# A decoder layer on eight cores: a head's query projection is moved between two steps of the attention loop, the score products alternate the two maps, and two small gate projections are put around the last head's product

## The chip, the cores and the metric

The kernel runs as one program on the 8 cores of one Trainium2 chip. The metric is the device time of the slowest core, in microseconds, as the median of several runs. Each core computes its own 128 tokens of the output and works alone: nothing is exchanged between cores.

## The reference

One decoder layer over x (1 x 1024 tokens x 1024). What matters here is the first part of it: differential attention with eight heads.

```python
proj = x @ w_in                       # q | k | v | rwkv columns | gates
q, k, v: 8 heads, two maps of 64 channels each for q and k, 128 for v
logits = q . k * 64**-0.5 + bias[rel]     (for each map c = 0, 1; causal)
p      = softmax(logits)
attn   = p[map 0] - lam * p[map 1]
o      = rms_norm(attn @ v) * (1 - lam_init)
...
rw_cols = rw_cols + shift_mu * (token_shift(rw_cols) - rw_cols)   # among them
rw_wd, rw_ad ("lora", 128 columns), rw_gd ("gate", 160 columns)
```

The recurrence (RWKV-7), cross attention and a SwiGLU FFN follow. The change touches none of them.

## The kernel before, in words

The program has three stages, each closed by a barrier of all engines: attention, recurrence, and the rest for the core's own tokens. The change lies in `attention_stage`.

**Products.** Every projection is an fp32 product made of three products of the parts "high" and "low" of both factors (L253, L254, L255). A weight tile (128 x 1024) is loaded by SyncE (L227), split by ScalarE into its high part (L234) and by VectorE into its low part (L240). `split.ready` makes TensorE wait for the low part, `split.used` tells that TensorE is done with an item. Three slots hold the parts.

**The loop over heads** (L471 to L480). TensorE runs, for head h, in this order:

- `score(h)` (L437): for each of two maps, two products 64 x 128 by 64 x 512 into PSUM banks 4, 5 (map 0) and 6, 7 (map 1). Map 0 reads SBUF partitions 0 to 63, map 1 partitions 64 to 127. A product in plain fp32 stands as two matmul records in the trace, so a head's four products are eight records.
- `turn_output(h - 1)` (L445): one 128 x 128 transpose of the head before, when VectorE has normed it (L648).
- `project(h + 1)`: the next head's keys, 48 matmuls of 512 columns into banks 0 and 1; then its queries, 24 matmuls of 128 columns into bank 2.
- `attend(h)`: eight transposes of the combined map into banks 3 and 4 (L451); then, as ScalarE has copied each half of them to SBUF (L545, `turned_out`), eight fp32 products with the values (L459), 16 records, into bank 2.

**The other engines, for head h.** VectorE adds mask and bias to both maps (L624, L625), takes the maxima (L628), combines the maps (L635, `combined`), makes the low part of the keys' weights of head h + 2 (L240), copies the next head's queries to SBUF (`take_queries`, L615, `q_out`), makes the next low part, and scales the head's output (L648). ScalarE stores the output of the head before (`store_output`, L522), runs the two exponentials (L533), copies the next keys (`take_keys`, L518, `k_out`), makes a high part (L234), copies the turned map (L545), makes another high part, and computes the norm's scale (L551 to L553).

**After the last head's scores** TensorE runs `low_rank()` in place of `project`: 48 matmuls of 512 columns for "lora", then two "gate" projections of 24 matmuls with 256 columns each, and then `attend(7)` and `turn_output(7)`. ScalarE ends with the store of the last output, a table load and a Tanh over "lora" (L554 to L557). Then the barrier; after it the first weights of the recurrence stage are loaded, split and used, and TensorE meanwhile has four matmuls (L904).

Of the kernel before, what the change touches and what calls it, by code (L numbers as in the profile page):

```python
# [21 lines left out]
P = 128  # L22
F32 = mybir.dt.float32
F32R = mybir.dt.float32r
ALU = mybir.AluOpType
ACT = mybir.ActivationFunctionType
# [4 lines left out]
S = 1024  # L31
OWN = S // CORES
OWN0 = S - OWN
# [224 lines left out]
def attention_stage(nc, m, d, lora):  # L258
    PS, cols, keep, xh, xl = m.PS, m.cols, m.keep, m.xh, m.xl
    GROUP = 4 * P  # L260
    with ExitStack() as ctx:
# [105 lines left out]
        def _(pe):  # L367
# [21 lines left out]
            def channels(n, out, tokens):  # L389

                wh, wl = split.parts(n)
                for k in range(KT):
                    last = product(nc, out, (wh[:, k], wl[:, k]), (xh[:, k, tokens], xl[:, k, tokens]), k == 0,
                                   k == KT - 1)
                return last
# [3 lines left out]
            pe.wait_ge(rel_in, 48)  # L399
            mm(PS[0:DA_HEADS, 4, 0:WIN], rel[:, :], pick[:, :], start=True, stop=True).then_inc(rel_mm, 1)  # L400

            def low_rank():

                split.ready(pe, at["lora"])
                pe.wait_ge(k_out, DA_HEADS)
                for half in range(2):
                    last = channels(at["lora"], PS[:, half, :], slice(half * HALF, (half + 1) * HALF))
                last.then_inc(split.used, 1)
                pe.wait_ge(exped, 2 * DA_HEADS)
                for j in range(2):  # L410
                    split.ready(pe, at["gate", j])
                    channels(at["gate", j], PS[:, 5 + j, 0:2 * P], slice(S - 2 * P, S)).then_inc(split.used, 1)

            def project(h):
                split.ready(pe, at["K", h])
                if h:
                    pe.wait_ge(k_out, h)
                for half in range(2):
                    last = channels(at["K", h], PS[:, half, :], slice(half * HALF, (half + 1) * HALF))
                last.then_inc(split.used, 1)  # L420
                split.ready(pe, at["Q", h])
                if h >= 2:
                    pe.wait_ge(out_stored, h - 1)
                channels(at["Q", h], PS[:, 2, 0:OWN], slice(OWN0, S)).then_inc(split.used, 1)

            def score(h):
                pe.wait_ge(k_out, h + 1)
                pe.wait_ge(q_out, h + 1)
                if h:
                    pe.wait_ge(exped, 2 * h)  # L430
                    pe.wait_ge(turned_out, 2 * h)
                else:
                    pe.wait_ge(bias_out, 4)
                for c in range(2):
                    rows = slice(DA_HD * c, DA_HD * c + DA_HD)
                    for half in range(2):
                        last = mm(PS[:, 4 + 2 * c + half, :], qT[rows, h % 2, :],  # L437
                                  kT[rows, h % 2, half * HALF:(half + 1) * HALF], start=True, stop=True)
                    last.then_inc(scores, 1)

            def turn_output(h):
                pe.wait_ge(out_normed, h + 1)
# [1 line left out]
                    pe.wait_ge(out_stored, h)  # L444
                turn(PS[:, 2, 2 * P:3 * P], onorm[:, :], m.c(C_IDENT)).then_inc(out_turned, 1)  # L445

            def attend(h):
                pe.wait_ge(combined, h + 1)
                for r in range(2):
                    for t in range(4):  # L450
                        last = turn(PS[:, 3 + r, t * P:(t + 1) * P], attn[:, (4 * r + t) * P:(4 * r + t + 1) * P],  # L451
                                    m.c(C_IDENT))
                    last.then_inc(turned, 1)
                for t in range(NT):
                    if t % 4 == 0:
                        pe.wait_ge(turned_out, 2 * h + t // 4 + 1)
                    if t == 0:
                        pe.wait_ge(q_out, min(h + 2, DA_HEADS))
                    last = mm(PS[:, 2, P:2 * P], attnT[:, t * P:(t + 1) * P], vtok[:, t, h * P:(h + 1) * P],  # L459
                              start=t == 0, stop=t == NT - 1)  # L460
                last.then_inc(out_mm, 1)

            project(0)
            pe.wait_ge(const_in, 16)
            pe.wait_ge(grid_in, 16)
            for h in range(DA_HEADS):
# [3 lines left out]
                    last.then_inc(flip_mm, 1)  # L470
            for h in range(DA_HEADS):  # L471
                score(h)
                if h:
                    turn_output(h - 1)
                if h + 1 < DA_HEADS:
                    project(h + 1)
                else:
                    low_rank()
                attend(h)
            turn_output(DA_HEADS - 1)  # L480

        @block.scalar
        def _(act):
# [19 lines left out]
            def shift_low_rank():  # L503

                act.wait_ge(cols_in, 16)
                split.wait_used(act, at["lora"])
                a.activation(lprev[:, 1:S], PS[:, 0:2, :].rearrange("p b n -> p (b n)")[:, 0:S - 1], ACT.Identity,
                             scale=m.col("mu_lora")).then_inc(lora_prev, 1)
                for j, name in enumerate(("mu_gate", "mu_gate2")):
                    split.wait_used(act, at["gate", j])  # L510
                    a.activation(gprev[:, j, :], PS[:, 5 + j, P - 1:2 * P - 1], ACT.Identity,
                                 scale=m.col(name)).then_inc(lora_prev, 1)

            def take_keys(h):
                split.wait_used(act, at["K", h])
# [9 lines left out]
            take_keys(0)  # L525
            split.hi(act, at["Q", 1])
            for h in range(DA_HEADS):
                if h:
                    store_output(h - 1)
                for c in range(2):  # L530
                    act.wait_ge(maxed, 2 * h + c + 1)
                    act.wait_ge(combined, h)
                    a.activation(prob[:, c, :], PS[:, 4 + 2 * c:6 + 2 * c, :].rearrange("p b n -> p (b n)"), ACT.Exp,  # L533
                                 bias=nmax[:, c:c + 1], accum_out=lsum[:, c:c + 1]).then_inc(exped, 1)
                if h + 1 < DA_HEADS:
                    take_keys(h + 1)
                if ahead("K", h + 2):
                    split.hi(act, ahead("K", h + 2))
                if h == DA_HEADS - 1:
                    shift_low_rank()  # L540
                for r in range(2):
                    act.wait_ge(turned, 2 * h + r + 1)
                    if h:
                        act.wait_ge(out_mm, h)
                    a.copy(attnT[:, r * HALF:(r + 1) * HALF], PS[:, 3 + r, :]).then_inc(turned_out, 1)  # L545
                if ahead("Q", h + 2):
                    split.hi(act, ahead("Q", h + 2))
                act.wait_ge(out_mm, h + 1)
                if h:
                    act.wait_ge(out_normed, h)  # L550
                chain.link(a.activation(squares[:, :], PS[:, 2, P:2 * P], ACT.Square, accum_out=ssq))  # L551
                chain.link(a.activation(lnv, ssq, ACT.Ln, bias=m.eps[:, 0:1], scale=1.0 / P))
                a.activation(rstd, lnv, ACT.Exp, scale=-0.5).then_inc(out_rstd, 1)  # L553
            store_output(DA_HEADS - 1)  # L554
            a.preload_act_table_set("sigmoid_and_others")
            act.wait_ge(lora_mixed, 1)
            a.activation(lora[0:LORA, :], lora[0:LORA, :], ACT.Tanh)  # L557

        @block.vector
        def _(dve):  # L560
# [37 lines left out]
            def mix_low_rank():  # L598

                dve.wait_ge(preset, 1)  # L600
                dve.wait_ge(keep_ready, 1)
                dve.wait_ge(lora_prev, 1)
                v.scalar_tensor_tensor(out=lora[:, :], in0=PS[:, 0:2, :].rearrange("p b n -> p (b n)"),
                                       scalar=m.kept("mu_lora"), in1=lprev[:, :], op0=ALU.mult,
                                       op1=ALU.add).then_inc(lora_mixed, 1)
                for j, name in enumerate(("mu_gate", "mu_gate2")):
                    dve.wait_ge(lora_prev, j + 2)
                    v.scalar_tensor_tensor(out=m.gate_lora[:, j, :], in0=PS[:, 5 + j, P:2 * P], scalar=m.kept(name),
                                           in1=gprev[:, j, :], op0=ALU.mult, op1=ALU.add).then_inc(lora_mixed, 1)

            def take_queries(h):
                split.wait_used(dve, at["Q", h])
                if h >= 2:
                    dve.wait_ge(scores, 2 * (h - 1))
                v.tensor_scalar(qT[:, h % 2, :], PS[:, 2, 0:OWN], DA_HD ** -0.5, None, ALU.mult).then_inc(q_out, 1)  # L615

            take_queries(0)
            split.lo(dve, at["Q", 1])
# [1 line left out]
            for h in range(DA_HEADS):  # L620
# [21 lines left out]
                    mix_low_rank()  # L642
                if ahead("Q", h + 2):
                    split.lo(dve, ahead("Q", h + 2))
                dve.wait_ge(out_rstd, h + 1)
                if h:
                    dve.wait_ge(out_turned, h)
                v.tensor_scalar(onorm[:, :], PS[:, 2, P:2 * P], rstd, None, ALU.mult).then_inc(out_normed, 1)  # L648


def recurrence_stage(nc, m, d, lora, late):
# [1807 lines left out]
```

## Time and profile before

| | |
|---|---|
| median of 3 runs | 1162.16 us (1161.63 to 1165.41) |
| span of the profiled execution, slowest core (core 7) | 1162.9 us |
| spans of the other cores | 1148.9 to 1159.3 us |
| TensorE busy | 1034.0 us (89%), granted clock 0.946 |
| VectorE, ScalarE, GpSimd busy | 607.1, 502.9, 258.8 us |
| the loop over heads on core 7 | from 134.78 us to the barrier at 300.9 us |

No device time of its own is listed for the profiled execution, only its span. The trace is that of core 7. A timeline row gives start, length, engine, line, operation, output and input tiles, count, and in brackets how long the engine was idle and what released it. Matmul records overlap: one of 128 columns is shown some 0.28 us long, while the next begins 0.11 us after it.

### The profile page before, as it was taken

The page shows a single profiled execution, that of the slowest core. Times are in us where ns is not written, and L with a number is a line of the kernel's source. Part 1 is how long each engine was busy: PE and PEld are TensorE (multiplying, and loading weights), DVE is VectorE, ACT ScalarE, POOL GpSimd, SP SyncE. Part 2 cuts the span into 40 slices and gives each one's busy share as a digit, 9 for nine tenths or more (in the row PEclk, how much of TensorE's full clock was granted, in tenths as well). Part 3 has the DMA queues.
Part 4 walks back from the last instruction along what each step waited for, and adds up shares of the span by engine and source line. Part 5 has one row for each costly group of instructions (what it writes and reads, how often), then busy time and mean ns, then how long its engine had stood idle before and what let it go on. Part 6 is the DMA issues. An engine that isn't in the chain of part 4 may idle for free. (4 is left out here: it accounts for less than half of the span.)

```text
span 1162.9 us, 29742 instructions; the slowest of 8 cores (1148.9 to 1162.9 us)
## 1 busy us (share of the span) xinstructions
PE 1034.0 (89%) x11208; PEld 787.0 (68%) x11208; DVE 607.1 (52%) x977; ACT 502.9 (43%) x780; POOL 258.8 (22%) x689
## 2 busy tenths in 40 slices
PE   5999999999599999999999999986775989879995
PEld 4876787878387777767767676754554767657774
DVE  2312345455164555555555554555443567568886
ACT  3211133333263635353535353524333555547774
POOL 1000100000005455445444445554300100000000
PEclk9999999999799999999999999997887899989998
DMA  8511312120244222212121221226553768639991
GB/s 191 176 37 38 77 41 69 39 53 1 55 102 111 41 44 41 43 33 51 32 41 33 46 38 38 41 39 196 154 171 122 249 208 266 204 115 304 304 354 46
DMA packets 147785, 123.34 MB, mean 106 GB/s; under 512 B 71216, under 2 KB 120128, under 8 KB 147648
## 3 DMA queue, kind: packets, MB, share of 16 engines
q1 hardware_dynamic: 142656, 104.22, 32.0%
q10 hardware_dynamic: 2880, 10.49, 3.1%
q0 software_dynamic: 2112, 6.75, 2.4%
q8 instruction: 93, 1.52, 0.6%
q14 instruction: 44, 0.36, 0.1%
HBM read 114.61 MB, written 6.83 MB: 104 GB/s over the span
## 5 line engine op out<-in xcount | busy, mean ns | idle before, releaser
L253 PE MATMUL PS<-x_high,high 128*128 128x512 f32 (+2 forms) x544 | 219.3, 403 | 7.2 <-DVE low L240 7.2
L255 PE MATMUL PS<-x_high,low 128*128 128x512 f32 (+2 forms) x544 | 200.1, 368 | 0.0
L254 PE MATMUL PS<-x_low,high 128*128 128x512 f32 (+2 forms) x544 | 199.9, 367 | 0.0
L240 DVE TENSOR_TENSOR low<-raw,high 128x1024 fp32r<-128x1024 f32 x75 | 92.6, 1234 | 163.0 <-ACT high L234 162.8
L253 PEld LDWEIGHTS PS<-x_high,high 128*128 128x128 f32 x544 | 104.7, 193 | 35.4 <-issue 13.7
L234 ACT CAST high<-raw 128x1024 fp32r<-128x1024 f32 x75 | 78.7, 1049 | 112.2 <-PE PS L255 49.1
L240 DVE TENSOR_TENSOR low<-late_raw,high 128x1024 fp32r<-128x1024 f32 (+1 forms) x91 | 107.6, 1195 | 37.1 <-ACT high L234 35.3
L1855 POOL TENSOR_TENSOR substitution_term<-blocks_inverted,blocks 64x15 f32<-64x15 f32 (+7 forms) x240 | 87.3, 364 | 135.0 <-DMA blocks<-maps_out 102.5
L255 PEld LDWEIGHTS PS<-x_high,low 128*128 128x128 f32 x544 | 104.9, 193 | 17.5
L234 ACT CAST high<-late_raw 128x1024 fp32r<-128x1024 f32 (+1 forms) x91 | 92.9, 1028 | 51.0 <-PE PS L255 50.7
L254 PEld LDWEIGHTS PS<-x_low,high 128*128 128x128 f32 x544 | 105.3, 194 | 10.5 <-issue 0.5
L1857 POOL TENSOR_TENSOR blocks_inverted<-blocks_inverted,substitution_term 64x15 f32<-64x15 f32 (+7 forms) x240 | 84.6, 352 | 34.7 <-POOL substitution_term L1855 0.4
L253 PE MATMUL PS<-high,x_high 128*128 128x512 f32 x160 | 67.5, 422 | 27.4 <-DVE low L240 24.9
L253 PE MATMUL PS<-high,turned_high 128*128 128x512 f32 (+1 forms) x160 | 64.5, 403 | 9.7 <-DVE low L240 6.2
L255 PE MATMUL PS<-high,x_low 128*128 128x512 f32 x160 | 65.3, 408 | 0.0
L254 PE MATMUL PS<-low,x_high 128*128 128x512 f32 x160 | 65.2, 407 | 0.0
L254 PE MATMUL PS<-low,turned_high 128*128 128x512 f32 (+1 forms) x160 | 61.8, 387 | 0.0
L255 PE MATMUL PS<-high,turned_low 128*128 128x512 f32 (+1 forms) x160 | 61.6, 385 | 0.0
L1870 POOL TENSOR_TENSOR turned_inverse<-inverse_blocks_by_head,const_sb 128x128 f32<-128x128 f32 x64 | 28.8, 471 | 129.7 <-DMA inverse_blocks_by_chunk<-blocks_back 116.1
L253 PEld LDWEIGHTS PS<-high,x_high 128*128 128x128 f32 x160 | 31.8, 199 | 37.3 <-issue 30.8
L1733 DVE TENSOR_TENSOR joined<-PS,const_sb 128x256 f32<-128x256 f32 x64 | 27.1, 423 | 57.3 <-PE PS L1090 46.7
L1728 DVE TENSOR_SCALAR state<-PS,chunk_end_decay 128x64 f32<-128x64 f32 x120 | 33.6, 280 | 41.2 <-PE PS L1225 40.0
(290 smaller groups left out, 1922.5 us busy)
## 6 DMA issues: line engine op xcount, KB each, us to landing
raw<-in_w_in SPq DMA_DIRECT2D x55, 512.0 KB, 4.7
late_raw<-in_w_ffn_in SPq DMA_DIRECT2D x31, 512.0 KB, 8.1
late_raw<-in_w_ffn_out SPq DMA_DIRECT2D x16, 512.0 KB, 8.4
late_raw<-in_w_ckv SPq DMA_DIRECT2D x14, 512.0 KB, 7.3
raw<-in_w_in ACTq DMA_DIRECT2D x12, 512.0 KB, 4.0
more_raw<-in_w_ffn_in SPq DMA_DIRECT2D x9, 512.0 KB, 6.9
raw<-in_xT SPq DMA_DIRECT2D x8, 512.0 KB, 9.8
maps_out<-update_maps SPq DMA_DIRECT2D x32, 128.0 KB, 4.1
```

What stands on the lines that cost most here:

```text
L234: self.nc.scalar.copy(self.parts(n)[0], self.view(self.raw, n % self.R, shape)).then_inc(self.hi_out, 1)
L240: self.nc.vector.tensor_tensor(low, self.view(self.raw, n % self.R, shape), high, ALU.subtract).then_inc(self.lo_out, 1)
L253: mm(out, left[0], right[0], start=start, stop=False)
L254: mm(out, left[0], right[1], start=False, stop=False)
L255: return mm(out, left[1], right[0], start=False, stop=stop)
L1728: v.tensor_scalar(H[:, (c + 1) % 4, :], PS[:, STATE + cc, l * CHUNK:(l + 1) * CHUNK], chunk_end[:, i % 2, c:c + 1], None, ALU.mult).then_i ...
L1733: return v.tensor_tensor(dst, quads(both(bank, 0, P)), m.half(which).unsqueeze(1).unsqueeze(1).to_broadcast([P, 2, 2, CHUNK]), ALU.mult)
L1855: chain.link(nc.gpsimd.tensor_tensor(part, inv[:, 0:c, j:j + 1].to_broadcast([CHUNK, c, n]), lt[:, j:j + 1, c:BLOCK].to_broadcast([CHUNK, ...
L1857: chain.link(nc.gpsimd.tensor_tensor(inv[:, 0:c, c:BLOCK], inv[:, 0:c, c:BLOCK], part, ALU.add))
L1870: nc.gpsimd.tensor_tensor(TH16[:, n % 2, cc, :, :].rearrange("p l (b i) -> p l b i", i=BLOCK), src.unsqueeze(2).to_broadcast([P, 2, NB, BL ...
```

## The change

- The query projection of head h + 1 leaves `project` and stands between the transposes of head h's map (`turn_maps`) and the products with the values (`attend`). It writes bank 5 in place of bank 2 for all heads but the first.
- The key projection is issued as two halves right after the scores; the transpose of the head before's output stands between the two halves.
- In `score` the loop over halves is outside and that over maps inside. The wait for `exped` is gone.
- After the last head: "lora" takes the keys' place, gate 0 the queries' place, gate 1 comes after `attend(7)`.
- ScalarE stores the output of the head before after the exponentials; at the end it first loads the table and runs Tanh, then takes gate 1's shift and stores the last output. VectorE mixes gate 0 before and gate 1 after its last scaling.

```diff
+            def project_keys(key, half):
+                split.ready(pe, at[key])
+                last = channels(at[key], PS[:, half, :], slice(half * HALF, (half + 1) * HALF))
+                if half:
+                    last.then_inc(split.used, 1)
+            def project_query(h):
                 split.ready(pe, at["Q", h])
-                if h >= 2:
-                    pe.wait_ge(out_stored, h - 1)
-                channels(at["Q", h], PS[:, 2, 0:OWN], slice(OWN0, S)).then_inc(split.used, 1)
+                channels(at["Q", h], PS[:, 5 if h else 2, 0:OWN], slice(OWN0, S)).then_inc(split.used, 1)
             def score(h):
                 pe.wait_ge(k_out, h + 1)
                 pe.wait_ge(q_out, h + 1)
                 if h:
-                    pe.wait_ge(exped, 2 * h)
                     pe.wait_ge(turned_out, 2 * h)
-                for c in range(2):
-                    rows = slice(DA_HD * c, DA_HD * c + DA_HD)
-                    for half in range(2):
+                for half in range(2):
+                    for c in range(2):
+                        rows = slice(DA_HD * c, DA_HD * c + DA_HD)
                         last = mm(PS[:, 4 + 2 * c + half, :], qT[rows, h % 2, :],
                                   kT[rows, h % 2, half * HALF:(half + 1) * HALF], start=True, stop=True)
...
             def attend(h):
+                if h:
+                    pe.wait_ge(out_stored, h)
                 for t in range(NT):
                     if t % 4 == 0:
                         pe.wait_ge(turned_out, 2 * h + t // 4 + 1)
-                    if t == 0:
-                        pe.wait_ge(q_out, min(h + 2, DA_HEADS))
...
             for h in range(DA_HEADS):
                 score(h)
-                if h:
-                    turn_output(h - 1)
+                pe.wait_ge(k_out, h + 1)
+                for half in range(2):
+                    project_keys(("K", h + 1) if h + 1 < DA_HEADS else "lora", half)
+                    if h and half == 0:
+                        turn_output(h - 1)
+                turn_maps(h)
                 if h + 1 < DA_HEADS:
-                    project(h + 1)
+                    project_query(h + 1)
                 else:
-                    low_rank()
+                    project_gate(0)
                 attend(h)
+            project_gate(1)
             turn_output(DA_HEADS - 1)
...
(ScalarE, after the last head)
-            store_output(DA_HEADS - 1)
             a.preload_act_table_set("sigmoid_and_others")
             act.wait_ge(lora_mixed, 1)
             a.activation(lora[0:LORA, :], lora[0:LORA, :], ACT.Tanh)
+            shift_gate(1, "mu_gate2")
+            store_output(DA_HEADS - 1)
...
(VectorE, after the last head)
+            mix_gate(1, "mu_gate2")
```

## Rows read from the trace of the kernel before

**Rows 1.** The page: its first line.

```profile
span 1162.9 us, 29742 instructions; the slowest of 8 cores (1148.9 to 1162.9 us)
```

**Rows 2.** Busy time by stretch, core 7: stretch, length, engines' busy, clock, DMA.

```profile
194.18:213.68 19.50, 18.87 (x106) 15.27 (x105) 10.31 (x15) 7.53 (x14) 0.00 (x0) 1.00 0.23 56
272.17:300.90 28.73, 22.39 (x131) 18.51 (x130) 11.70 (x17) 10.79 (x22) 0.00 (x0) 0.96 0.01 1
```

**Rows 3.** Timeline of core 7, from head 2's last query matmul to head 4's keys.

```profile
190.50 0.28 PE L255 MATMUL PS<-x_high,low 128*128 128x128 f32 x1
...
190.61 1.06 PE L451 MATMUL PS<-const_sb,own_receptance 128*128 128x128 f32 x8
191.38 1.07 ACT L545 COPY attn_turned<-PS 128x512 f32<-128x512 f32 x2 [1.13 <-PE PS L451]
191.50 0.28 DVE L615 TENSOR_SCALAR queries<-PS 128x128 f32<-128x128 f32 x1
...
192.22 2.02 PE L459 MATMUL PS<-v_tokens,attn_turned 128*128 128x128 f32 x16 [0.55 <-ACT attn_turned L545]
...
194.18 1.99 PE L437 MATMUL PS<-keys,queries 64*128 64x512 f32 x8
...
195.62 0.35 DVE L648 TENSOR_SCALAR out_normed<-PS,attn_small 128x128 f32<-128x128 f32 x1 [0.89 <-ACT attn_small L553]
...
196.25 0.30 PE L445 MATMUL PS<-const_sb,out_normed 128*128 128x128 f32 x1
...
196.49 0.47 PE L253 MATMUL PS<-x_high,high 128*128 128x512 f32 x1
```

**Rows 4.** The same timeline: the combined map, the first query matmul, a key weight's low part.

```profile
204.49 1.28 DVE L635 SCALAR_TENSOR_TENSOR own_receptance<-prob,attn_small 128x1024 f32<-128x1024 f32 x1 [0.17 <-DVE prob L632]
...
207.49 0.22 PE L253 MATMUL PS<-x_high,high 128*128 128x128 f32 x1
...
209.86 1.23 DVE L240 TENSOR_TENSOR low<-raw,high 128x1024 fp32r<-128x1024 f32 x1 [4.09 <-ACT high L234]
```

**Rows 5.** TensorE's waits, 134 to 301 us: sum, times, longest.

```profile
PE PS L459 <- ACT attn_turned L545: 4.5, 8, 0.6
```

**Rows 6.** Head 3's scores: timeline in two narrow windows, then the group's durations and starts.

```profile
194.18 0.71 PE L437 MATMUL PS<-keys,queries 64*128 64x512 f32 x2
...
194.18 1.14 PE L437 MATMUL PS<-keys,queries 64*128 64x512 f32 x4
...
L437 PE MATMUL PS<-keys,queries x8: 589/589/693, 194.2 to 195.6; 64*128 64x512 f32 x8
```

**Rows 7.** Timeline of core 7 from the first gate projection to the next stage.

```profile
285.53 0.28 PE L253 MATMUL PS<-x_high,high 128*128 128x256 f32 x1
...
291.28 1.03 PE L451 MATMUL PS<-const_sb,own_receptance 128*128 128x128 f32 x8
...
292.29 0.35 DVE L608 SCALAR_TENSOR_TENSOR gate_lora<-PS,one_minus_mu,gate_prev 128x128 f32<-128x128 f32 x1 [2.81 <-ACT gate_prev L511]
...
292.92 2.02 PE L459 MATMUL PS<-v_tokens,attn_turned 128*128 128x128 f32 x16 [0.60 <-ACT attn_turned L545]
...
295.94 0.20 ACT L553 ACTIVATE attn_small<-attn_small 128x1 f32<-128x1 f32 x1
...
297.61 1.28 ACT L555 ACT_TABLE_LOAD   x1
298.91 1.06 ACT L557 ACTIVATE lora<-lora 64x1024 f32<-64x1024 f32 x1
...
300.93 1.23 SPq L227 DMA_DIRECT2D raw<-in_w_in  x2
```

**Rows 8.** The recurrence stage's first product of weights, core 7.

```profile
310.22 0.76 PE L253 MATMUL PS<-x_high,high 128*128 128x512 f32 x1 [7.18 <-DVE low L240]
```

**Rows 9.** TensorE, 310 to 320 us, core 0 and then core 1: length, busy, clock, DMA.

```profile
310.00:320.00 10.00, 10.00 (x51) 1.00 0.19 52
...
310.00:320.00 10.00, 9.26 (x30) 0.74 0.19 52
```

More of the change, by code:

```diff
@@ L400, in _, with project_gate @@
             mm(PS[0:DA_HEADS, 4, 0:WIN], rel[:, :], pick[:, :], start=True, stop=True).then_inc(rel_mm, 1)
-            def low_rank():
-                split.ready(pe, at["lora"])
-                pe.wait_ge(k_out, DA_HEADS)
-                for half in range(2):
[L407 to L415, printed above, removed]
-                if h:
[L417 to L420, printed above, removed]
+            def project_gate(j):
+                split.ready(pe, at["gate", j])
+                channels(at["gate", j], PS[:, 5 + j, 0:2 * P], slice(S - 2 * P, S)).then_inc(split.used, 1)
+            def project_keys(key, half):
[4 more added lines that the diff above has]
+            def project_query(h):
                 split.ready(pe, at["Q", h])
-                if h >= 2:
-                    pe.wait_ge(out_stored, h - 1)
-                channels(at["Q", h], PS[:, 2, 0:OWN], slice(OWN0, S)).then_inc(split.used, 1)
+                channels(at["Q", h], PS[:, 5 if h else 2, 0:OWN], slice(OWN0, S)).then_inc(split.used, 1)
             def score(h):
@@ L433, in score @@
                     pe.wait_ge(bias_out, 4)
-                for c in range(2):
-                    rows = slice(DA_HD * c, DA_HD * c + DA_HD)
-                    for half in range(2):
+                for half in range(2):
+                    for c in range(2):
+                        rows = slice(DA_HD * c, DA_HD * c + DA_HD)
                         last = mm(PS[:, 4 + 2 * c + half, :], qT[rows, h % 2, :],
                                   kT[rows, h % 2, half * HALF:(half + 1) * HALF], start=True, stop=True)
-                    last.then_inc(scores, 1)
+                        if half:
+                            last.then_inc(scores, 1)
             def turn_output(h):
@@ L445, in turn_output, with turn_maps @@
                 turn(PS[:, 2, 2 * P:3 * P], onorm[:, :], m.c(C_IDENT)).then_inc(out_turned, 1)
-            def attend(h):
+            def turn_maps(h):
                 pe.wait_ge(combined, h + 1)
@@ L453, in attend @@
                     last.then_inc(turned, 1)
+            def attend(h):
+                if h:
+                    pe.wait_ge(out_stored, h)
                 for t in range(NT):
@@ L461, in attend @@
                 last.then_inc(out_mm, 1)
-            project(0)
+            for half in range(2):
+                project_keys(("K", 0), half)
+            project_query(0)
             pe.wait_ge(const_in, 16)
@@ L472, in _ @@
                 score(h)
-                if h:
-                    turn_output(h - 1)
+                pe.wait_ge(k_out, h + 1)
+                for half in range(2):
+                    project_keys(("K", h + 1) if h + 1 < DA_HEADS else "lora", half)
+                    if h and half == 0:
+                        turn_output(h - 1)
+                turn_maps(h)
                 if h + 1 < DA_HEADS:
-                    project(h + 1)
+                    project_query(h + 1)
                 else:
-                    low_rank()
+                    project_gate(0)
                 attend(h)
+            project_gate(1)
             turn_output(DA_HEADS - 1)
@@ L508, in shift_low_rank, with shift_gate @@
                              scale=m.col("mu_lora")).then_inc(lora_prev, 1)
[L509 to L512, printed above, removed]
+            def shift_gate(j, name):
+                split.wait_used(act, at["gate", j])
+                a.activation(gprev[:, j, :], PS[:, 5 + j, P - 1:2 * P - 1], ACT.Identity,
+                             scale=m.col(name)).then_inc(lora_prev, 1)
             def take_keys(h):
@@ L527, in _ @@
             for h in range(DA_HEADS):
-                if h:
-                    store_output(h - 1)
                 for c in range(2):
@@ L534, in _ @@
                                  bias=nmax[:, c:c + 1], accum_out=lsum[:, c:c + 1]).then_inc(exped, 1)
+                if h:
+                    store_output(h - 1)
                 if h + 1 < DA_HEADS:
@@ L547, in _ @@
                     split.hi(act, ahead("Q", h + 2))
+                if h == DA_HEADS - 1:
+                    shift_gate(0, "mu_gate")
                 act.wait_ge(out_mm, h + 1)
@@ L605, in mix_low_rank, with mix_gate @@
                                        op1=ALU.add).then_inc(lora_mixed, 1)
[L606 to L609, printed above, removed]
+            def mix_gate(j, name):
+                dve.wait_ge(lora_prev, j + 2)
+                v.scalar_tensor_tensor(out=m.gate_lora[:, j, :], in0=PS[:, 5 + j, P:2 * P], scalar=m.kept(name),
+                                       in1=gprev[:, j, :], op0=ALU.mult, op1=ALU.add).then_inc(lora_mixed, 1)
             def take_queries(h):
@@ L614, in take_queries @@
                     dve.wait_ge(scores, 2 * (h - 1))
-                v.tensor_scalar(qT[:, h % 2, :], PS[:, 2, 0:OWN], DA_HD ** -0.5, None, ALU.mult).then_inc(q_out, 1)
+                v.tensor_scalar(qT[:, h % 2, :], PS[:, 5 if h else 2, 0:OWN], DA_HD ** -0.5, None, ALU.mult).then_inc(q_out, 1)
             take_queries(0)
@@ L644, in _ @@
                     split.lo(dve, ahead("Q", h + 2))
+                if h == DA_HEADS - 1:
+                    mix_gate(0, "mu_gate")
                 dve.wait_ge(out_rstd, h + 1)
```

## The prediction, made before the changed kernel was run

> **What bounds the kernel now.** I read the page first, for the span and for where TensorE is less than full [rows 1]; then the busy time cut at the start of each head's scores [rows 2]; then one steady head, instruction by instruction [rows 3, 4]; then TensorE's waits [rows 5], the inside of a score step [rows 6], and the end of the stage [rows 7]. In a steady head TensorE is busy 18.87 of 19.50 us at full clock, VectorE half and ScalarE under half of it [rows 2]. So a head costs TensorE's own matmuls and the places where TensorE stands still, and only these can be won. Counting the matmuls in [rows 3, 4] by their spacing: keys 11.0 us for 48 (196.49 to 207.49), queries 2.64 for 24 at the 0.11 between 190.50 and 190.61, turns 0.88 for 8, values 1.85 for 16 (2.02 less the last record's 0.28, plus one spacing), scores four steps of 0.43, as below. Two places are empty. After the turn of the map TensorE waits for ScalarE's copy of it (0.55 us idle; eight heads wait 4.5 us in all [rows 5]). After the scores it waits until VectorE has normed the last head's output, to turn it: the last score pair starts at 195.58 (194.18 + 1.99, less a record's 0.59) and holds the array 0.43 us, the keys start at 196.49 [rows 3, 6]. The last stretch is different: 28.73 us with TensorE busy 22.39 [rows 2], and its end hangs on ScalarE: scale, store, table load, Tanh, one after the other, up to 299.97, then the barrier at 300.93 [rows 7].
>
> **Part 1, the queries between turn and use.** Nothing is added to TensorE: 24 matmuls change place. Where one kind of 128-column matmul follows another without a wait, the records overlap by 0.17 us (query at 190.50 lasting to 190.78, turn at 190.61 [rows 3]). At the use they stand 0.55 apart. The change makes that junction one of the first kind, so it gives 0.55 + 0.17 = 0.72 us a head. With the 4.5 us that [rows 5] sum over eight heads this is 4.5 + 8 x 0.17 = 5.8 us, of which about 5.0 before the last head's scores and 0.8 in the last head. The cover must be long enough. Call T the end of the keys (207.49 in [rows 4]). ScalarE has its key copy and a high part to do first and is free when the low part starts, T + 2.37; its two copies of the turned map last 1.07, so the halves are there at about T + 3.0 and T + 3.5. TensorE turns until T + 0.9, projects until T + 3.6 and uses the second half from T + 4.5. It waits for neither. Is the map combined in time for the earlier turn? It is at 205.77, 11.6 us after the scores' start, and the turn comes 12.9 after it. Yes, by 1.3 us.
>
> What is late next is the query copy, which the scores now need right after the values. VectorE's low part ends at T + 3.6, the last query matmul at T + 3.8. From there to the end of the copy I take 0.5 us: two waits and 0.28 us [rows 3]. It lands at T + 4.3, the scores would start at T + 5.6: 1.3 us to spare. Were that cover gone, TensorE would stand 0.5 to 0.8 us a head. Behind VectorE's wait only the next low part is queued, and ScalarE's high part for it ends about T + 4.5, so nothing is held up. Bank 5 is free then, since the combined map implies that both exponentials are done. Bounds for the part: 0.6 a head if the two junctions cost 0.1 more, 0.75 if none does; 4.8 to 6.0 us.
>
> **Part 2, the output's turn between the key halves.** From the last score pair to the keys it is now 196.49 - 195.58 = 0.91 us [rows 3, 6]. Straight after the scores it should be 0.43, or 0.54 with the 0.11 that lie between the last value matmul's slot (192.22 + 1.85 = 194.07) and the first score (194.18) [rows 3]. The turn itself then costs 0.11 to 0.23 inside the stream. So the gain is 0.15 to 0.38 a head. In head 1 the output was normed earlier and the gap is smaller, so I put nothing there. I take 0.22 for five heads and 0.3 for the last: 1.4 us, bounds 0.5 to 2.3.
>
> **Part 3, alternating maps.** The eight records of a head already go in pairs: two start at 194.18 (both within 0.71 us), four lie within 1.14 us, all eight within 1.99, at 589 to 693 ns each [rows 6]. So the second pair starts at 194.73 (194.18 + 1.14 - 0.59), the fourth at 195.58: steps of 0.43 us. The maps lie on different partitions and their matmuls run side by side in the old order too. Four steps of 0.43 us are the least that one map's four records take. I cost the new order at nothing. Bounds from the same rows: no gain below the four steps; if the pairing broke altogether, 4 x 0.43 = 1.72 us a head lost. The Trainium skill, in "TensorE: Matmul & The Clock Gate" (Part 2, What happens when you issue a matmul), says that only weight loads are pulled ahead while matmuls stay in program order. The trace does not agree: in program order the second map's first record could not start beside the first map's first one. The sum goes by the rows.
>
> **Part 4, the last head.** The two gates take 5.75 us for 48 matmuls (285.53 to 291.28 [rows 7]), 2.88 each. Gate 1 moves behind the product with the values. So the use at 292.92 comes 5.0 + 1.1 (heads before), 0.8 + 0.3 (this head) and 2.9 (gate 1) earlier: 10.1 us, at 282.8. From there, with the offsets of [rows 7]: the scale is ready 3.2 us later (292.92 to 296.14), at 286.0; table load 1.28 and Tanh 1.06, to 288.4. TensorE meanwhile runs gate 1 from 284.7 to 287.6 and turns the output; ScalarE shifts gate 1 (about 0.4, to 288.8), then stores the output (0.3, to 289.1); VectorE's mix (0.35) ends at 289.3. Barrier and first load were 0.96 us behind the last engine (299.97 to 300.93), so 290.3. All in all 300.93 - 290.3 = 10.6 us. The overlap of table load and Tanh with gate 1 pays for the shift, mix and store put behind them, with 0.5 us over; between 0 and 1.
>
> **What follows it.** The next stage begins with loads issued behind the barrier, and its first product starts 9.3 us after them [rows 8]; nothing in it starts by another clock than the barrier, and every core makes the same gain, so I carry it over whole. One thing moves freely: the TensorE clock. It fell in the quiet at the barrier and came back at different moments, so that core 0 has 1.00 and core 1 has 0.74 from 310 to 320 us [rows 9]; between the levels of 1.2 and 2.4 GHz that is 2.6 us. The slow cores had drawn badly. I put 0, bounds -2.6 and +2.6.
>
> **The sum.** 5.8 + 1.4 + 0 + 2.9 + 0.5 = 10.6 us. The profiled span is 1162.9 [rows 1], the median of the runs 1162.16, 0.7 below; I carry that difference over: 1162.9 - 10.6 = 1152.3 for the span, 1151.6 for the median.
>
> **Rivals.** (a) The query copy is not covered: the scores wait for it in seven heads. [Rows 3] speak against it with 1.3 us to spare. If 0.8 us a head showed, 5.6 us come back: 1157.2. (b) The gain is made, and given back further on, in the recurrence stage's waits or in clock lost there: for it speaks only that TensorE's cores differ by some us in what they draw [rows 9]. If all but 1 to 3 us is lost: about 1160. (c) Slower: the alternating order breaks the pairs. The place is the score step, the price up to 1.72 us x 8 = 13.8; the gain of 10.6 is used up from 1.3 us a head; whole, it gives 1165.4. Against it: the rows show pairing for the order that looks less suited. (d) Matmuls do keep their order, as a mechanism of this kernel: then four records of one map go before the other map's first, and the second map's start beside the fourth: seven steps of 0.43, against five in the new order, so 0.86 us a head is won besides: 1151.6 - 6.9 = 1144.7. This is what that sentence of the Trainium skill ("TensorE: Matmul & The Clock Gate") would make of it. [Rows 6] show four steps now, fewer than either, so it has little left. (e) The change doesn't do what it says: the copy still holds TensorE up since ScalarE runs it behind a key copy and a high part; then part 1 is gone: 1157.4. The slack of 0.6 us at the first half speaks against it.
>
> **How the numbers follow.** Forecast 0.78; (a) and (e) together 0.09; (b) 0.07; (c) 0.03; (d) 0.03. The forecast's own terms span 8.2 to 12.2 us, which with the clock gives 1147.4 to 1156.6. Reaching to (a) and (e), the range is 1147.4 to 1157.4; outside lie (b), (c), (d) and a little of the rest. 0.3% of this time, 3.5 us, is about what a measurement tells from no change. Faster by more: the forecast, (a), (e), (d) and part of (b), 0.93; within it, the rest of (b) and a mild (c), 0.05; slower 0.02.
>
> **What would show it.** In the changed trace: heads 18.6 us apart in place of 19.50; the idle ahead of the value product near 0; the keys' first matmul 0.45 to 0.55 us after the last score pair; the queries' copy ended over 1 us before the scores; score steps still 1.99 us for eight records, in pairs; table load and Tanh under gate 1; the next stage's first load near 290.3 on core 7. I would be wrong if the scores show a wait for the queries, if the pairs of records come apart, or if the stage ends 10 us earlier and the kernel does not.

## The result, and the profile after

Timed beside the kernel before, the changed kernel took 0.9888 of its time, 95% interval 0.9854 to 0.9922; timed again in more rounds, 0.9923 (0.9886 to 0.9960). Forecast was 1151.6 of 1162.16 us, 0.9909, within both. Both intervals lie below 1: the kernel is faster, by 0.4 to 1.5%. Executions in which one die showed a lower granted clock are left out of these ratios (in the first comparison two of the changed kernel's four and one of four of the kernel before).

The profiled execution has a span of 1146.9 us, 16.0 less than before. Not all of that is the change. On its slowest core (core 0) the page and the busy time by stretch show the following; the two stretches are head 3 and the last head with the barrier, and answer to [rows 2].

```profile
span 1146.9 us, 29736 instructions; the slowest of 8 cores (1135.5 to 1146.9 us)
```

```profile
192.85:211.37 18.52, 18.52 (x106) 15.13 (x105) 10.40 (x15) 7.32 (x14) 0.00 (x0) 1.00 0.22 59
266.95:291.04 24.09, 21.78 (x132) 18.30 (x131) 11.22 (x17) 10.46 (x23) 0.04 (x1) 1.00 0.01 1
```

A head has no idle place left in the records (18.52 of 18.52 busy; before 18.87 of 19.50), and the last stretch fell from 28.73 to 24.09. The timeline of head 3 answers to [rows 3, 4]; from here on a row is start, length, engine, line, as there.

```profile
187.19 0.39 PE L255 MATMUL PS<-x_high,low 128*128 128x512 f32 x1
187.41 1.03 PE L443 MATMUL PS<-const_sb,own_receptance 128*128 128x128 f32 x8
...
190.80 0.28 PE L255 MATMUL PS<-x_high,low 128*128 128x128 f32 x1
190.92 2.00 PE L453 MATMUL PS<-v_tokens,attn_turned 128*128 128x128 f32 x16
...
192.85 1.99 PE L428 MATMUL PS<-keys,queries 64*128 64x512 f32 x8
...
194.76 0.51 PE L253 MATMUL PS<-x_high,high 128*128 128x512 f32 x1
195.10 0.40 PE L254 MATMUL PS<-x_low,high 128*128 128x512 f32 x1
195.34 0.39 PE L255 MATMUL PS<-x_high,low 128*128 128x512 f32 x1
...
200.13 0.39 PE L255 MATMUL PS<-x_high,low 128*128 128x512 f32 x1
200.36 0.27 PE L437 MATMUL PS<-const_sb,out_normed 128*128 128x128 f32 x1
200.39 0.48 PE L253 MATMUL PS<-x_high,high 128*128 128x512 f32 x1
200.70 0.40 PE L254 MATMUL PS<-x_low,high 128*128 128x512 f32 x1
...
203.15 1.28 DVE L643 SCALAR_TENSOR_TENSOR own_receptance<-prob,attn_small 128x1024 f32<-128x1024 f32 x1 [0.17 <-DVE prob L640]
...
205.94 0.27 PE L443 MATMUL PS<-const_sb,own_receptance 128*128 128x128 f32 x1
```

The value product starts 0.12 us after the last query matmul (190.80 to 190.92) and waits for nothing. The keys start 0.51 us after the last score pair (194.25, which is 192.85 + 1.99 - 0.59), where it was 0.91. The combined map is ready 1.5 us before its turn (204.43 to 205.94; forecast 1.3). The query copy, from the group of its instructions in this stretch (durations, first and last start), starts at 191.3 and lasts 0.29, so it is there 1.2 us ahead of the scores at 192.85:

```profile
L623 DVE TENSOR_SCALAR queries<-PS x2: 291/292/293, 191.3 to 209.8; 128x128 f32<-128x128 f32 x2
```

The end of the stage, timeline of the same core, answers to [rows 7]:

```profile
283.79 1.95 PE L453 MATMUL PS<-v_tokens,attn_turned 128*128 128x128 f32 x16
...
285.50 0.36 PE L253 MATMUL PS<-x_high,high 128*128 128x256 f32 x1
...
286.96 1.28 ACT L559 ACT_TABLE_LOAD   x1
...
288.25 1.06 ACT L561 ACTIVATE lora<-lora 64x1024 f32<-64x1024 f32 x1
288.45 0.27 PE L437 MATMUL PS<-const_sb,out_normed 128*128 128x128 f32 x1
289.22 0.35 ACT L514 ACTIVATE gate_prev<-PS,cols_sb 128x128 f32<-128x128 f32 x1
289.47 0.26 ACT L525 ACTIVATE attn_out<-PS 128x128 f32<-128x128 f32 x1
289.67 0.35 DVE L616 SCALAR_TENSOR_TENSOR gate_lora<-PS,one_minus_mu,gate_prev 128x128 f32<-128x128 f32 x1 [2.20 <-ACT gate_prev L514]
...
291.02 6.99 SPq L227 DMA_DIRECT2D raw<-in_w_in  x3
...
291.04 1.13 PE L915 MATMUL PS<-lora,lora_up 64*128 64x512 f32 x4 [2.31 <-PEq L167]
```

The table load now runs beside gate 1 (matmuls from 285.50 to the transpose at 288.45), and Tanh starts as gate 1 ends, nearly as forecast. VectorE's mix comes last, up to 290.02, and the next stage's first load 1.0 us behind it.

**A ruler finer than the time.** Spans of single executions scatter by some us, so I compare the *loop*: from a core's first score matmul to the first matmul of the next stage. It is the same within 0.2 us on all cores of a run, but for one thing: it is 1.6 to 1.9 us longer on cores whose clock falls to the lower level at the first scores, which then take up to 3.7 us in place of 1.99. Two cores of the changed kernel show it, core 0 and then core 1, each over its own first scores (TensorE: stretch, length, busy, clock, DMA):

```profile
135.78:139.15 3.37, 3.37 (x9) 0.57 0.57 125
...
133.72:135.71 1.99, 1.99 (x9) 1.00 0.54 139
```

I call the two kinds "full clock" and "half clock at the first score". Before, the loop took 164.35 us at full clock (one core) and 166.04 to 166.22 at the half (seven). After, it took 153.58 to 153.66 (five cores) and 155.26 to 155.29 (three). So the change gives 10.7 to 10.9 us (forecast 10.6), 0.93% of 1162. What follows the loop took 855.5 us before and 855.4 after, as a mean over the eight cores. That these agree so closely is luck: in the second profile of the changed kernel the mean is 851.7. On the slowest cores it was 862.0 (1162.9 - 300.9) and 855.9 (1146.9 - 291.0), while core 0 started its loop 1.0 us later: 10.9 + 6.1 - 1.0 is the 16.0 of the spans, of which 5 are what a slowest core happened to draw.

### The profile page after: what moved, and what is told of

Its sections match the earlier page's. It is cut to its first block and busy times, and to the rows that moved or that the text cites. A ratio compares the mean times of both kernels' runs of the same rounds, so it can differ in the third digit from the quotient of the medians.

```text
span 1146.9 us, 29736 instructions; the slowest of 8 cores (1135.5 to 1146.9 us)
## 1 busy us (share of the span) xinstructions
PE 1023.8 (89%) x11208; PEld 781.0 (68%) x11208; DVE 607.2 (53%) x977; ACT 501.2 (44%) x780; POOL 257.3 (22%) x689
## 5 line engine op out<-in xcount | busy, mean ns | idle before, releaser
L1866 POOL TENSOR_TENSOR substitution_term<-blocks_inverted,blocks 64x15 f32<-64x15 f32 (+7 forms) x240 | 83.4, 348 | 131.6 <-DMA blocks<-maps_out 99.1
L1868 POOL TENSOR_TENSOR blocks_inverted<-blocks_inverted,substitution_term 64x15 f32<-64x15 f32 (+7 forms) x240 | 87.5, 365 | 34.7 <-POOL substitution_term L1866 0.4
```

Source lines behind the costliest of these rows:

```text
L1866: chain.link(nc.gpsimd.tensor_tensor(part, inv[:, 0:c, j:j + 1].to_broadcast([CHUNK, c, n]), lt[:, j:j + 1, c:BLOCK].to_broadcast([CHUNK, ...
L1868: chain.link(nc.gpsimd.tensor_tensor(inv[:, 0:c, c:BLOCK], inv[:, 0:c, c:BLOCK], part, ALU.add))
```

## The experiments

The first three do one part of the change alone, on the kernel before. The first two of them also leave out the wait for `exped` and wait for the stored output ahead of the values, as the changed kernel does; what that alone is worth was not tried.

**The queries alone.**

```diff
-    project keys(h + 1), queries(h + 1) -> bank 2; turn map; values
+    project keys(h + 1); turn map; queries(h + 1) -> bank 5; values   # heads 0 to 6
```

> The kernel before with one part of the change: the query projection of the next head stands between the transposes of the map and the products with the values (into bank 5), in heads 0 to 6. Everything else as before, the last head too. My theory: the one idle place ahead of the value product goes, 0.73 us a head, so heads are 18.74 us apart (19.47 to 19.50 before), and from a core's first score matmul to the first matmul of the next stage it is 7 x 0.73 = 5.1 us less: 159.2 us for a core whose clock is full at the first score (before: 164.35), 161.0 for one at the half clock (before: 166.15). Rival, that the scores now wait for the query copy: 0.5 us or more of it is missing, heads over 19.2 apart.

Measured: heads 18.62 apart, the loop 158.37 to 158.55 at full clock and 160.00 to 160.29 at the half: 5.8 to 6.2 us less. That is 0.8 more than expected, and the timeline (core 3) tells where it is:

```profile
203.57 1.99 PE L428 MATMUL PS<-keys,queries 64*128 64x512 f32 x8
205.62 0.30 PE L436 MATMUL PS<-const_sb,out_normed 128*128 128x128 f32 x1
205.75 0.47 PE L253 MATMUL PS<-x_high,high 128*128 128x512 f32 x1
```

The keys stand 0.13 us behind the output's transpose, before 0.24 (196.25 and 196.49 in [rows 3]). This kernel had also lost the key projection's second wait, one that is already met. The experiment with one met wait less, below, takes that up.

**The output's transpose alone.**

```diff
-    scores; turn output(h - 1); keys half 0, half 1; ...
+    scores; keys half 0; turn output(h - 1); keys half 1; ...   # ScalarE stores behind the exponentials
```

> The kernel before with another part alone: the transpose of the head before's output stands between the two halves of the key projection, and ScalarE stores that output after the exponentials. My theory: the wait behind the scores goes and a restart inside the key stream is paid: 0.18 to 0.21 us a head, so heads 19.26 to 19.30 apart, and 1.2 to 1.7 us less over the loop (162.9 or 164.7 by the clock at the first score). Rival: the transpose inside the stream costs as much as the wait did; nothing gained, 19.47.

Measured: heads 19.28 to 19.31 apart, the loop 163.29 to 163.54 and 164.94 to 165.07: 0.8 to 1.2 us less. The heads are as expected, 0.16 to 0.19 us closer, but the loop gains less than the 1.2 to 1.7 us expected: the first two heads gained next to nothing.

**The last head alone.**

```diff
-    lora; gate 0; gate 1; turn map; values; turn output   | store, table load, Tanh
+    lora; turn map; gate 0; values; gate 1; turn output   | table load, Tanh, shift gate 1, store
```

> The kernel before with the last head's part alone: gate 0 between the last map's transposes and its use, gate 1 behind the use, table load and Tanh ahead of gate 1's shift and the last store. My theory: heads stay 19.47 to 19.50 apart; the stage ends 4.2 us earlier (gate 1 moved 2.9, the idle ahead of the last use 0.8, the tail 0.5): 160.1 or 161.9 from the first score to the next stage's first matmul. Rival: shift, mix and store behind Tanh take what gate 1 gave, and it ends under 2 us earlier. The three single parts should add up to the 10.7 to 10.9 us of the whole change.

Measured: 4.4 us less at full clock and 4.5 at the half, as means (159.88 to 160.03, and 161.35 to 161.78), against 4.2 expected; heads as before. The queries' share without the met wait is read head by head, against the kernel below that lacks only this wait: 0.7 to 0.8 us in each of seven heads, 5.2 in all. The three parts then give 5.2 + 1.0 + 4.5 = 10.7 us, the whole of the change. Alternating the maps is in none of them.

**The changed kernel with the maps in the old order.**

```diff
-                for half in range(2):
-                    for c in range(2):
+                for c in range(2):
+                    for half in range(2):
```

> The changed kernel with the scores in the old order (both halves of map 0, then both of map 1). My theory: the two maps' matmuls run side by side in either order, so eight records still take 1.99 us, heads stay 18.53 us apart and the loop 153.6 us (full clock at the first score) or 155.3 (half). Rival, that matmuls keep their program order: 0.86 us a head more, heads 19.4 apart, loop 160.5.

Measured: 18.53 apart, loop 153.64 to 153.70 and 155.25 to 155.35. The order is worth nothing, and the rival that matmuls keep program order is out.

**The maps apart.** To see that pairs in the records are pairs in the array:

```diff
                 for c in range(2):
+                    if c:
+                        pe.wait_ge(scores, 2 * h + 1)
```

> The changed kernel with the scores in the old order and a wait of TensorE between the maps: map 1's products start only when map 0's are done. It prices the pairing. My theory: what runs side by side must now run one after the other: four more steps of 0.43 us and a hand-over of 0.1 to 0.4, so heads 20.4 to 20.7 us apart in place of 18.53, and the loop 15 to 17 us longer than the changed kernel's, longer than the loop before the change. Rival, that the pairs are a matter of how the records are written and nothing overlaps: under 0.5 us a head.

Measured: heads 20.61 apart, 2.08 more, and the loop 19.8 us longer than the changed kernel's, against 15 to 17 expected. The excess is in head 0, 5.2 us longer: there the sparser scores and the keys behind them ran partly at the lower clock. TensorE on core 3 from 131.4 to 138.4 and from 138.4 to 145 us (length, busy, clock, DMA):

```profile
131.40:138.40 7.00, 6.85 (x8) 0.54 0.54 150
138.40:145.00 6.60, 6.60 (x22) 0.71 0.00 0
```

In the later heads the eight score records (core 3) now fill 4.08 us in place of 1.99:

```profile
197.85 4.08 PE L430 MATMUL PS<-keys,queries 64*128 64x512 f32 x8
201.87 0.49 PE L253 MATMUL PS<-x_high,high 128*128 128x512 f32 x1
```

So the overlap is real. Of the 2.08 us a head, 1.72 are the four more steps that the slower rival counted; the other 0.36 is mostly the hand-over between the maps, which only this kernel's wait asks for. The rival's price was sound, but its condition never came. The Trainium skill says in "TensorEngine Tiling (Array Packing)" (Key Properties) that tiles of the array work independently and may load weights and multiply in parallel; the trace agrees, with 1.99 us against 4.08.

**The query copy late.**

```diff
-                take_queries(h + 1); split.lo(dve, ahead("Q", h + 2))
+                split.lo(dve, ahead("Q", h + 2)); take_queries(h + 1)
```

> The changed kernel with VectorE's query copy put behind its second low part of weights. It takes away the cover that I counted (1.3 us to spare). My theory: that low part ends at the moment at which the scores start now, so the copy ends 0.4 us after it and the scores wait: 0.6 us a head (0.4 to 0.8), in heads 1 to 7, so heads 19.1 us apart and the loop 4.2 us longer than the changed kernel's. Rival, that another wait covers it or that the scores had no such slack at all: no difference, or over 1.3 us a head.

Measured: heads 19.02 to 19.15 apart, 0.5 more, loop 157.14 to 157.28 and 158.77 to 158.99: 3.6 us more, against 4.2 expected. Core 3's timeline and TensorE's waits:

```profile
190.68 1.23 DVE L240 TENSOR_TENSOR low<-raw,high 128x1024 fp32r<-128x1024 f32 x1 [0.69 <-ACT high L234]
191.82 0.28 DVE L623 TENSOR_SCALAR queries<-PS 128x128 f32<-128x128 f32 x1
...
192.35 1.99 PE L428 MATMUL PS<-keys,queries 64*128 64x512 f32 x8 [0.47 <-DVE queries L623]
```

```profile
PE PS L428 <- DVE queries L623: 5.6, 8, 2.4
```

A copy later by one low part shows as a wait of 0.47 us. The copy starts 1.9 us behind the value product (189.89) in place of 0.4 (191.3 against 190.92), and of these 1.5 us the scores show 0.5. So 1.0 us of slack was there, where I had counted 1.3 and left out the 0.25 us from the copy's end to the scores (192.10 to 192.35). Rival (a) has the right place; it only lacks the condition.

**Both transposes together.**

```diff
-                    if h and half == 0:
-                        turn_output(h - 1)
+                if h:
+                    turn_output(h - 1)      # behind both key halves, ahead of turn_maps(h)
```

> The changed kernel with the output's transpose put right ahead of the map's transposes, behind both key halves. In the changed kernel the first 512-column product behind a transpose takes 0.11 us more than its spacing of 0.227, and the transpose a slot of 0.03. My theory: this restart is paid once a head less, so the transpose costs 0.11 in place of 0.14 us: heads 18.50 apart, 0.2 us less over the loop, no more. Rival: ScalarE's store now delays its key copy and its copies of the turned map by 0.4 us, and the value product waits: heads 18.6 or more.

Measured: heads 18.47 apart, 0.06 less in place of 0.03; loop 153.27 to 153.31 and 154.90 to 154.96, 0.35 less, where 0.2 was expected. Where the other 0.03 us a head comes from was not tried. ScalarE's delay stays hidden.

**One met wait less, on the kernel before.**

```diff
                 split.ready(pe, at["K", h])
-                if h:
-                    pe.wait_ge(k_out, h)
```

> The kernel before, with one wait of TensorE taken out that another has already met: the key projection's for the key copy, which the scores ahead of it have waited for. In the run with the queries alone moved, which lacked this wait too, heads came 0.11 us closer than the sum allowed, and the step from the output's transpose to the keys was 0.126 in place of 0.232. If a wait that is already met costs TensorE 0.107 us where nothing is queued ahead of it, heads are 19.36 to 19.40 apart in place of 19.47 to 19.50. Rival: such waits cost nothing, and heads stay at 19.47.

Measured: heads 19.33 to 19.40 apart, mean 19.36, so 0.11 us closer; loop 163.93 to 163.97 and 165.41 to 165.62. On core 3 the keys start 0.12 us behind the transpose:

```profile
195.42 0.30 PE L443 MATMUL PS<-const_sb,out_normed 128*128 128x128 f32 x1
195.54 0.47 PE L253 MATMUL PS<-x_high,high 128*128 128x512 f32 x1
```

Here a wait that is already met costs TensorE 0.11 us, where only one short transpose stands ahead of it. In head 0, where the scores stand ahead, taking it out changed nothing (19.07 us to the next head in both kernels, at full clock), and in head 1 next to nothing; so the loop gains 0.4 to 0.6 us, and not seven times 0.11. That is what the first experiment had over, and part of what moving the transpose won: with the queries moved and this wait gone, heads were 18.62 apart, and moving the transpose (with the maps' order, worth nothing) brought 18.53, 0.09 and not 0.18. That the transpose's own two waits cost less inside the key stream, where matmuls are queued ahead of them, I only infer.

**The changed kernel again, and a version past it.** The loop shows one place more. Ahead of the first scores TensorE is idle 2.4 us, for VectorE has four bias sums, a low part and then the query copy to do. The version combines the transposes together with:

```diff
+            split.lo(dve, at["K", 1])
+            take_queries(0)
             for b in range(4):          # bias sums
...
-            split.lo(dve, at["K", 1])
-            take_queries(0)
...
-            ScalarE: shift_gate(1)
+            VectorE: the same shift, then the mix
```

> The changed kernel itself, timed again in more rounds beside the kernel before. By its loop, 10.7 to 10.9 us shorter on every core, I expect 0.990 to 0.992 of the time before if nothing else moves. The first comparison gave 0.9888; if it stays there, something outside the loop over heads gives 2 us more, which the spans behind the loop should show.

> A version past both: the changed kernel with (1) the output's transpose ahead of the map's transposes, (2) VectorE's low part of head 1's keys and its first query copy put ahead of the four bias sums that open the loop, (3) gate 1's shift on VectorE. By (1) 0.35 us less, as run. By (2) the first scores wait for the last bias sum alone and start 1.4 to 1.5 us earlier behind the last flip; if the shorter gap also keeps TensorE's clock full on cores where it had fallen, 1.7 us more there. By (3) 0.4 us less at the stage's end. Together 2.2 to 3.9 us under the changed kernel, 0.997 to 0.998 of it. Rival: the first scores turn out to be held by something else, and only 0.7 us comes.

Measured: the changed kernel 0.9923 (0.9886 to 0.9960) of the kernel before, just above the 0.990 to 0.992 expected, and this version 0.9895 (0.9854 to 0.9937), both in the same rounds. The two intervals overlap, so the times alone don't part them. The traces do. First the changed kernel's first scores, then this version's:

```profile
135.78 3.37 PE L428 MATMUL PS<-keys,queries 64*128 64x512 f32 x8 [2.38 <-DVE queries L623]
```

```profile
132.17 1.99 PE L428 MATMUL PS<-keys,queries 64*128 64x512 f32 x8 [0.94 <-DVE bias L607]
```

The idle fell from 2.38 to 0.94 us, and all eight cores had the full clock at the first score, where in the changed kernel's two profiles it was five and two of eight. The loop is 152.75 to 152.83 on every core: 0.8 under the changed kernel at full clock, 2.5 under it where the clock had fallen; with 1.4 us ahead of the loop that is 2.2 to 3.9 us, as expected. That the clock owes its level to the shorter gap was not tried apart. For it speaks a count: in the ten profiles with the same 2.4 us of idle there and the scores side by side, 31 of 80 cores kept the full clock, and here all eight did.

## Why the prediction was right, point by point

- **What bounds a head.** TensorE's own work and two empty places. After the change heads are 18.53 us apart (forecast 18.6), TensorE without idle.
- **The queries.** 0.72 us a head forecast, 0.74 found once the met wait is taken off. The query copy ended 1.2 us ahead (forecast 1.3), and when an experiment made it late, the wait appeared at the expected place, with 1.0 us of slack used up first.
- **The output's transpose.** 0.22 us a head forecast, 0.16 to 0.19 measured, and 1.4 us forecast for the loop, 0.8 to 1.2 measured. That the number is close is partly luck. About 0.11 us of the gap was not a wait for VectorE, as I had it, but a wait already met. And two errors nearly cancel: the matmul behind the transpose starts 0.03 us after it, not 0.11 to 0.23, but then the second one comes late (below).
- **Alternating maps.** Nothing, and nothing was found. The pairs were in the old order already, in both traces.
- **The last head.** From its scores to the next stage 28.7 to 28.8 us before, 24.1 after: 4.65, against 0.8 + 0.3 + 2.9 + 0.5 = 4.5. In the loop, the 0.4 us too much for the transpose is offset by 0.2 us too little each for the queries and the last head: the sum came out closer than its terms. The tail behind the last value product's start was forecast at 7.5 us and is 7.2 (283.79 to 291.02).
- **What follows.** I carried the gain over whole, and nothing contradicts it. The stretch behind the loop differs by several us between executions (means of 855.4 and 851.7 in the changed kernel's two), so the traces alone can't show that no us was lost. Rival (b), nearly all of the gain given back, would be 0.998 of the time before and is out: both intervals lie below it.
- **What I did not see.** That 0.11 us of the gap between scores and keys was a wait already met; that the clock at the first score decides 1.7 us per core; and that the idle ahead of it could be shortened.

## What to carry to other kernels

Read a junction by start to start, and ask of each wait not only who releases it but whether the engine has work queued while it passes it. Move work that nobody awaits to a place where a copy is awaited, and then count the cover of what becomes late next, on the engine that does the copy. Before trusting a reordering of independent matmuls, look whether the trace already runs them side by side.

## What the runs showed of the hardware

- Two 64-row matmul streams on different partitions run side by side whatever their program order: 1.99 us for eight records of 512 columns, 4.08 when a wait parts them.
- One wait that was already met cost TensorE 0.11 us a head where a single short transpose stood ahead of it, and nothing where eight score matmuls did (one wait less: 19.47 to 19.36 us a head, and 19.07 in head 0 both times).
- Behind a transpose the next product starts after 0.03 us, but the one after that comes 0.31 us later at 512 columns, where the spacing is 0.23 (200.36, 200.39, 200.70 in the timeline above); behind the scores it is 0.34 (194.76, 195.10). Here each of these two changes of kind costs about 0.1 us.
- After 2.4 us of idle the clock fell at the first scores on 49 of 80 cores, and head 0's scores took 3.3 to 3.7 us there (3.37 in the row above); on the other 31, and on all eight cores after 0.94 us of idle, they took 1.99.
